# Running sums of the stick-breaking attention from fp32r halves of the softplus, and a new order of two weight splits

**Profiler page.** One profiled execution on the slowest core, in us unless ns is written; L12 is line 12 of the kernel. 1 busy time (PEld: TensorE's weight loads), 2 busy tenths in 40 slices (PEclk: granted clock), 3 DMA queues, 4 the chain that ended last, 5 costly groups with the idle time before them and its releaser, 6 DMA issues.

```text
span 978.0 us, 19166 instructions
## 1 busy us (share of the span) xinstructions
PE 962.9 (98%) x6234; PEld 874.8 (89%) x6234; DVE 680.1 (70%) x1377; ACT 607.0 (62%) x1030; POOL 330.1 (34%) x148
## 2 busy tenths in 40 slices
PE   8999999999999999999999999999999999999998
PEld 5887889999999999999999999888888888888877
DVE  6636763999975888888888884555555555556763
ACT  6477654266665888888888885455545555556553
POOL 0002130088887777777777774000000000000000
PEclk9999999999999999999999999999999999999999
DMA  8573423045454444444444455555567776555521
GB/s 314 216 260 128 167 108 130 1 138 186 178 186 173 154 170 159 163 166 155 171 152 170 152 171 174 194 192 194 193 220 249 237 236 236 193 193 194 193 87 43
DMA packets 43947, 171.03 MB, mean 175 GB/s; under 512 B 5091, under 2 KB 6540, under 8 KB 42252
## 3 DMA queue, kind: packets, MB, share of 16 engines
q1 hardware_dynamic: 43536, 170.56, 49.9%
q10 hardware_dynamic: 380, 0.07, 0.0%
HBM read 168.50 MB, written 2.11 MB: 174 GB/s over the span
## 4 chain that ended last, share of the span: by engine, by line
PE 82%; POOL 7%; DVE 5%; issue 4%; DMA 1%; ACT 1%; SPq 0%; POOLq 0%; DVEq 0%; ACTq 0%
PE pair L1441 12%; PE pair L1444 11%; PE pair L1443 11%; PE bank L1137 11%; PE bank L1139 11%; PE bank L1138 11%; POOL t_lo L1109 7%; PE pair L1402 3%; PE pair L1162 2%; PE pair L1163 2%; PE pair L1164 2%; DVE w_lo L686 1%; DMA t_raw<-v_chunks 1%; PE bank L1484 1%; PE bank L1483 1%
## 5 line engine op out<-in xcount | busy, mean ns | idle before, releaser
L545 ACT ACTIVATE t_hi<-t_raw 128x1024 fp32r<-128x1024 f32 x256 | 270.2, 1056 | 168.3 <-DMA t_raw<-v_chunks 163.8
L1109 POOL TENSOR_TENSOR t_lo<-t_raw,t_hi 128x1024 fp32r<-128x1024 f32 x130 | 311.4, 2409 | 154.4 <-ACT t_hi L545 154.4
L1137 PE MATMUL bank<-xt_hi,t_hi 128*128 128x256 f32 x1024 | 290.7, 284 | 1.6 <-POOL t_lo L1109 1.6
L1139 PE MATMUL bank<-xt_hi,t_lo 128*128 128x256 f32 x1024 | 290.4, 284 | 0.0
L1138 PE MATMUL bank<-xt_lo,t_hi 128*128 128x256 f32 x1024 | 290.4, 284 | 0.0
L839 DVE TENSOR_TENSOR t_lo<-t_raw,t_hi 128x1024 fp32r<-128x1024 f32 x126 | 154.4, 1226 | 139.0 <-ACT t_hi L545 138.9
L1441 PE MATMUL pair<-t_hi,g_hi 128*128 128x512 f32 x512 | 200.0, 391 | 1.9 <-DVE g_lo L1019 1.8
L1443 PE MATMUL pair<-t_lo,g_hi 128*128 128x512 f32 x512 | 199.5, 390 | 0.0
L1444 PE MATMUL pair<-t_hi,g_lo 128*128 128x512 f32 x512 | 199.5, 390 | 0.0
L1137 PEld LDWEIGHTS bank<-xt_hi,t_hi 128*128 128x128 f32 x1024 | 196.9, 192 | 2.0 <-POOL t_lo L1109 2.0
L1139 PEld LDWEIGHTS bank<-xt_hi,t_lo 128*128 128x128 f32 x1024 | 196.9, 192 | 0.0
(11 more groups left out here) (247 smaller groups left out, 1281.1 us busy)
## 6 DMA issues: line engine op xcount, KB each, us to landing
t_raw<-u_chunks SPq DMA_DIRECT2D x128, 512.0 KB, 3.2
t_raw<-v_chunks SPq DMA_DIRECT2D x128, 512.0 KB, 3.4
w_raw<-w_in SPq DMA_DIRECT2D x4, 2048.0 KB, 8.4
w_raw<-w_query SPq DMA_DIRECT2D x4, 2048.0 KB, 7.8
w_raw<-w_in SPq DMA_DIRECT2D x8, 512.0 KB, 8.8
w_raw<-w_out SPq DMA_DIRECT2D x2, 2048.0 KB, 7.7
wg_raw<-w_gate SPq DMA_DIRECT2D x8, 512.0 KB, 5.0
h<-x SPq DMA_DIRECT2D x2, 512.0 KB, 4.2
```

The costliest lines, as they stand in the source:

```text
L545: nc.scalar.activation(t_hi[:, q % RING, :], t_raw[:, q % RING, :], ACT.Copy).then_inc(t_hi_ready, 1)
L1109: nc.gpsimd.tensor_tensor(t_lo[:, q, :], t_raw[:, q, :], t_hi[:, q, :].bitcast(f32), ALU.subtract).then_inc(t_lo_pool, 1)
L1137: mm(dst, ah, bh, start=(c == 0), stop=False)
L1139: ins = mm(dst, al, bh, start=False, stop=(c == n - 1))
```

**Timings so far.**

| | before |
|---|---|
| median of 3 runs | 980.71 us (979.47 to 982.4) |
| profiled execution, its own time | 979.75 us |
| span of the profile | 978.0 us |
| TensorE busy | 962.9 us (98%) |
| VectorE busy | 680.1 us (70%) |
| ScalarE busy | 607.0 us (62%) |
| GpSimd busy | 330.1 us (34%) |
| granted TensorE clock, mean | 1.0 of full speed |

**Computes.**

```python
for qb in range(S // SB_Q_BLOCK):
    q0 = qb * SB_Q_BLOCK
    kv_len = q0 + SB_Q_BLOCK
    z = jnp.einsum('bthd,bshd->bhts', q_b, k_b) * scale
    strict = jnp.arange(kv_len)[None, :] < t[:, None]
    log_1m = jnp.where(strict, jax.nn.log_sigmoid(-z), 0.0)
    acc = lax.cumsum(log_1m, axis=3, reverse=True) - log_1m
    w = jnp.where(strict, jnp.exp(jax.nn.log_sigmoid(z) + acc), 0.0)
    outs.append(jnp.einsum('bhts,bshd->bthd', w, v_b).astype(q.dtype))
```

**Modification.** The masked softplus is copied to fp32r by ScalarE (sp_hi, in the place of sb_w), VectorE subtracts it from the softplus (sp_lo, in the place of sb_sp), and a copy of the two constant matrices is made in fp32r (tri_r). Each running sum becomes two sets of fp32r products, one with sp_hi and one with sp_lo. On ScalarE the high half of group 7 moves behind the first Exp of the softmax; on VectorE the residual of group 6 moves to where that of group 7 was (behind the softmax chain), and the residual of group 7 moves behind the inverse of the norms.

```diff
--- before.py
+++ after.py
@@ -147,6 +147,9 @@
         probs_t = tile("probs_t", [P, 4, 512], ZONE + 4 * 3072)
         sb_sp = tile("sb_sp", [P, 2, 1536], ZONE + 4 * 5120)
         sb_w = tile("sb_w", [P, 2, 1536], ZONE + 4 * 8192)
+        sp_hi = tile("sp_hi", [P, 2, 1536], ZONE + 4 * 8192, f32r)
+        sp_lo = tile("sp_lo", [P, 2, 1536], ZONE + 4 * 5120, f32r)
+        tri_r = tile("tri_r", [P, 2, P], ZONE + 4 * 4096, f32r)
         qkt_m = tile("qkt_m", [P, 8, SEQ], ZONE + 4 * 11264)
         xs = tile("xs", [P, TT, D], ZONE + 4 * 5120)
         tab_in = tile("tab_in", [REL + 1, TAB + NH], ZONE + 4 * 8192)
@@ -221,6 +224,7 @@
         qk_mean, qk_root, qk_normed = sem("qk_mean"), sem("qk_root"), sem("qk_normed")
         qkt_done, qkt_out = sem("qkt_done"), sem("qkt_out")
         z_done, z_softplus, sp_added, sp_masked = sem("z_done"), sem("z_softplus"), sem("sp_added"), sem("sp_masked")
+        tri_ready, sp_split_hi, sp_split_lo = sem("tri_ready"), sem("sp_split_hi"), sem("sp_split_lo")
         cum_done, w_exp, w_masked = sem("cum_done"), sem("w_exp"), sem("w_masked")
         qk_done, qk_biased, s_shifted, s_exp = sem("qk_done"), sem("qk_biased"), sem("s_shifted"), sem("s_exp")
         pt_done, pt_out, pv_done, pv_out = sem("pt_done"), sem("pt_out"), sem("pv_done"), sem("pv_out")
@@ -443,8 +447,10 @@
             for e in range(2):
                 nc.scalar.activation(sb_sp[:, e, :], sb_sp[:, e, :], ACT.Ln, bias=1.0).then_inc(z_softplus, 1)
             nc.scalar.preload_act_table(ACT.Exp)
+            for e in range(2):
+                act.wait_ge(sp_masked, e + 1)
+                nc.scalar.activation(sp_hi[:, e, :], sb_sp[:, e, :], ACT.Copy).then_inc(sp_split_hi, 1)
             split_group(6)
-            split_group(7)
             for e in range(2):
                 act.wait_ge(cum_done, e + 1)
                 for b in range(3):
@@ -452,6 +458,7 @@
                                          scale=SCALE).then_inc(w_exp, 1)
             act.wait_ge(s_shifted, 1)
             nc.scalar.activation(s0[:, :, :], s0[:, :, :], ACT.Exp).then_inc(s_exp, 1)
+            split_group(7)
 
             def weights_out(b):
                 act.wait_ge(pt_done, b + 1)
@@ -751,7 +758,11 @@
                 dve.wait_ge(z_softplus, e + 1)
                 nc.vector.tensor_tensor(sb_sp[:, e, :], sb_sp[:, e, :], sb_w[:, e, :], ALU.add).then_inc(sp_added, 1)
             value_out(1, 0)
-            split_group(6)
+            nc.vector.tensor_copy(tri_r[:, :, :], cst[:, 1:3, :]).then_inc(tri_ready, 1)
+            for e in range(2):
+                dve.wait_ge(sp_split_hi, e + 1)
+                nc.vector.tensor_tensor(sp_lo[:, e, :], sb_sp[:, e, :], sp_hi[:, e, :].bitcast(f32),
+                                        ALU.subtract).then_inc(sp_split_lo, 1)
             value_out(1, 1)
             dve.wait_ge(bias_loaded, 16)
 
@@ -781,7 +792,7 @@
                 dve.wait_ge(s_exp, [1, 3][tt])
                 link(nc.vector.tensor_reduce(SUM[:, 8 * tt:8 * tt + 8], s[:, :, :], AX.X, ALU.add))
                 link(nc.vector.reciprocal(SUM[:, 8 * tt:8 * tt + 8], SUM[:, 8 * tt:8 * tt + 8]))
-            split_group(7)
+            split_group(6)
             for tt in range(TT):
                 dve.wait_ge(pv_done, tt + 1)
                 r = SUM[:, 8 * tt:8 * tt + 8].unsqueeze(2).to_broadcast([P, NH, HD])
@@ -1229,17 +1241,20 @@
 
 
             def running_sum(e):
-                pe.wait_ge(sp_masked, e + 1)
-                lower, upper = sb_sp[:, e, 0:1024], sb_sp[:, e, 1024:1536]
-                for b in range(2):
-                    mm(bank[3 * e + b][:, :], neg_tri, lower[:, 512 * b:512 * (b + 1)], start=False, stop=False,
-                       skip_group_check=True)
-                    mm(bank[3 * e + b][:, :].rearrange("p (i t) -> p i t", i=2)[:, :, P:SEQ], neg_ones,
-                       upper[:, 256 * b:256 * (b + 1)].rearrange("p (i t) -> p i t", i=2), start=False, stop=True,
-                       skip_group_check=True)
-                mm(bank[3 * e + 2][:, :], neg_tri, upper, start=False, stop=True,
-                   skip_group_check=True).then_inc(cum_done, 1)
-
+                tri, ones = tri_r[:, 0, :], tri_r[:, 1, :]
+                for k, half_of, ready in ((0, sp_hi, sp_split_hi), (1, sp_lo, sp_split_lo)):
+                    pe.wait_ge(ready, e + 1)
+                    lower, upper = half_of[:, e, 0:1024], half_of[:, e, 1024:1536]
+                    for b in range(2):
+                        mm(bank[3 * e + b][:, :], tri, lower[:, 512 * b:512 * (b + 1)], start=False, stop=False,
+                           skip_group_check=True)
+                        mm(bank[3 * e + b][:, :].rearrange("p (i t) -> p i t", i=2)[:, :, P:SEQ], ones,
+                           upper[:, 256 * b:256 * (b + 1)].rearrange("p (i t) -> p i t", i=2), start=False,
+                           stop=(k == 1), skip_group_check=True)
+                    ins = mm(bank[3 * e + 2][:, :], tri, upper, start=False, stop=(k == 1), skip_group_check=True)
+                ins.then_inc(cum_done, 1)
+
+            pe.wait_ge(tri_ready, 1)
             running_sum(0)
             pe.wait_ge(v_out, 4)
             softmax_scores(0, 0, 0, 4, 6)
```

**After the run.** The kernel now needs 0.76% more time.

The changed kernel took 987.65 us (median of 4 runs, 986.96 to 989.26), and the kernel before, run beside it, 980.24 us. The ratio is 1.0076 with a 95% interval of 1.006 to 1.0092: slower by 7.4 us.

A forecast was written before the change was run, and what follows sets the result against it. TensorE was taken to bound the kernel nearly everywhere. A late xs idles it 6 us over the old time, the 2.2 us gain already counted; 980.7 + 5.5, rounded down for overlap, gives 986.2 us, range 980.5 to 989.5.

The forecast's parts named there:

- The gain of the running sums: Running sums on TensorE: 3.4 us before, 1.8 us as two fp32r sets; both together free 3.2 us, about 2.2 reaching the output projection.
- pt_raw, the small load of the embedding input: Load behind group 9's, waiting for the second residual to end near 119.0: lands near 127.5 us and not 119.0.
- ScalarE begins group 8: ScalarE first converts the late pt_raw and the embedding weights (2.6 us), so group 8 begins near 130.1, before at 124.72.
- xs, the scaled input of the query projection: Ahead of the query projection: xs comes 5 to 7 us later than at 135.95, and TensorE idles.
- 980.7 + 5.5: Forecast sum: the old time plus the net loss, with 6 us over the old time rounded down, gives 986.2 us.
- Rounded down for what may overlap: Allowance in the forecast sum: 6 us of TensorE idling over the old time entered as 5.5 for possible overlap.
- The strongest way to the other side: Late pt_raw is hidden, by an earlier landing or squares that don't wait for it; the gain stands alone: 978.5 us.

**Why the prediction was right.**

The forecast was a slower kernel, 986.2 us, with a range of 980.5 to 989.5; the measured time is 987.65 us, and 980.24 for the kernel before. The main cause is the one that was forecast: the moved residual of group 7 holds back the small load of pt_raw, since SyncE issues that load behind the load of group 9, which waits for the residual. With only the load of pt_raw moved ahead of that of group 9, the changed kernel took 978.34 us, 0.9973 (0.9961 to 0.9984) of the kernel before. With only the order of the splits changed and the running sums left in fp32, it took 989.82 us, 1.0089 (1.0074 to 1.0104) of it. So the order of the splits makes all of the loss, and the late small load is the path by which it does.

- *The gain of the running sums was put at 3.2 us of TensorE, of which about 2.2 reach the output projection.* The stretch from the last product ahead of the sums to the first output projection went from 28.25 to 26.38 us, 1.87 us. Roughly right, and for the reason given: TensorE now stands 1.2 us in a wait for VectorE's softmax chain, which takes 15.2 us from its first operation to its last and took 15.8 before, and 0.3 us for the copy of the values. A product of 512 columns is a 0.23 us step in fp32r and took 0.86 us in fp32.
- *pt_raw, the small load of the embedding input, lands near 127.5 us instead of 119.0.* It landed at 129.03, in an execution that ran 1.62 us late from its first 15 us on; that is the forecast to 0.1 us. The term was right because its three parts were read from rows: where the residual would begin, how long it is (4.42 us), and how far behind its end the load lands (8.5 us before, 8.4 after).
- *ScalarE begins group 8, the first of the query weights, near 130.1 instead of 124.72.* It began at 131.49, within 0.3 us of the forecast when the 1.62 us are taken off. The 3.15 us that ScalarE had spare ahead of group 8 in the kernel before took up part of the delay, and that had been counted.
- *xs, the scaled input of the query projection, comes 5 to 7 us later, through ScalarE's squares, GpSimd's subtraction of group 8 and the norm.* Its transposes began 7.28 us later, 5.7 without the late start. The size is right, and partly by luck: the forecast kept the distance of the kernel before from the start of group 8 to these transposes, 11.2 us, and it became 11.7, but what stood still in it was another operation. Of the 8.0 us for which TensorE then waited, 3.5 us are VectorE's first xs standing still beside GpSimd's subtraction of group 8: 4.30 us in place of 0.75. With that subtraction given to VectorE behind the second xs, xs took 0.75 us, the wait was 4.48 us and the kernel took 984.15 us. The kernel before had a milder form of it, an operation on 128x1 elements that took 2.25 us beside the same subtraction, and the forecast rested on that. The Trainium skill, page "SBUF — State Buffer", section "SBUF: two separate sides", describes it as an exclusive lock on a port pair that the two engines share: the one that starts first holds it for a whole instruction, and the other is blocked. The trace agrees: xs and the subtraction end within 0.6 us of each other, xs had begun 0.74 us behind the subtraction, and the same operation takes 0.75 us when GpSimd is idle.
- *The step that failed: the sum "980.7 + 5.5" held nothing for the clock.* TensorE idled for 8.0 us, its granted clock fell, and it was 0.50 from 143.2 to 148.0 us, behind the wait. The stretch from the transposes to the query projection took 9.56 us in place of 7.41. This is 2.15 us that the forecast left out, and more than the 1.5 us by which its time was low (1.9 us when its rise of 5.5 is set against the measured 7.4). With 30 added matmuls in the wait the clock stayed at full speed and the same stretch took 7.33 us (the kernel took 987.01 us, and the noise of the times is too wide to show the gain). With the wait cut to 4.48 us, by GpSimd's subtraction given to VectorE, it took 8.89. The Trainium skill, page "TensorE: Matmul & The Clock Gate", section "What's actually happening", says that the engine runs at 1.2 GHz when idle and at 2.4 GHz once busy; the windows of this trace show these two levels, 0.50 and 1.00.
- *"Rounded down for what may overlap".* Nothing overlapped: all later stages ran as before, and the differences of four stretches up to 152.79 us (9.43 us) account for the difference of the spans (9.5 us). The 0.5 us taken off for it (6 us of idle time less the rounding gave the 5.5) have nothing in the trace that stands for them.
- *The strongest way to the other side, a late pt_raw that is hidden and the gain alone, 978.5 us.* pt_raw was not hidden: ScalarE waited 13.1 us for it. With pt_raw early the kernel took 978.34 us, nearly that figure, but beside a kernel before at 981.25 us in place of the 980.7 of the sum, so the gain was 2.9 us and not 2.2.

What stays open is how much the running sums in fp32r would bring with the splits in their old order; that wasn't tried.

**What to carry to other kernels.**

When a piece of work that frees a buffer is moved, look at what stands behind its load in the same issuing queue: here a 256 KB load with no need of that buffer came 8.4 us late (10.0 in the profile, less the late start of 1.6) because it was issued behind one that had. Before a move, list for each load the last wait ahead of it in program order, and put loads that wait for nothing in front of those that wait. And price a new wait of TensorE at its length plus what the lower clock takes from the work behind it, here 2.15 us behind a wait of 8.0 us, and 1.48 behind one of 4.5.

**What the runs showed of the hardware that was not expected.**

- The granted clock fell at places with short waits too, and not in every execution. The changed kernel's profile had 0.66 from 10 to 15 us where before had 1.00, with the same program there, and TensorE's last product ahead of the sums came 1.62 us later. The profile of the kernel with pt_raw ahead had 0.57 from 112 to 116 us, behind waits of 1.13 and 0.56 us, and its first products of the output projection ran at steps of 0.43 us in place of 0.23; the changed kernel had the same two waits and 1.00 there. So that profile's span (977.3 us, 978.0 before) shows only 0.7 us of the 2.9 us that the medians show. What makes the difference between executions stays open. Differences of 1 to 2 us between single profiles must be read against the clock of each stretch.
- VectorE's 128x1024 scaling of fp32 was held for 3.55 us by one GpSimd subtraction, while VectorE's operations with a PSUM input ran beside GpSimd at their usual length (two of 128x512 took 1.52 us in the changed kernel beside GpSimd, and 1.53 in the kernel before with GpSimd idle).
